# Probability-value products one head at a time, with high and low parts of the values side by side

## The chip, the cores and the metric

The kernel runs on all 8 cores of one Trainium2 chip. Each core computes the output for its own 128 tokens of a sequence of 1024; nothing is exchanged between cores. The metric is the device time of the slowest core in microseconds (us). Five engines of a core run their own instruction streams and wait for each other through semaphores: TensorE (PE) multiplies matrices, VectorE (DVE) and ScalarE (ACT) work element by element and can read PSUM, where PE leaves its results, GpSimd (POOL) works on SBUF alone, and SyncE (SP) starts the transfers from HBM.

## What is computed

A decoder block: a token mixer with three branches (a short convolution, forgetting attention, a longer convolution), cross-attention to a memory, and a feed-forward part, all in fp32. The change touches the forgetting attention, 16 heads of 64 channels:

```
def forgetting_attention(q, k, v, log_f):
    ...
    for i in range(T // Q_BLOCK):
        ...
        s = jnp.where(causal, s + decay, -jnp.inf)
        p = jax.nn.softmax(s, axis=-1)
        outs.append(jnp.einsum("bhqk,bkhd->bqhd", p.astype(v.dtype), v[:, :k_end]))
    return jnp.concatenate(outs, axis=1)
```

The last line, probabilities times values, is what changes. On a core it is one block of 128 queries against 1024 keys (padded and masked on the earlier cores).

## The kernel before

**Two parts of a number.** PE multiplies in a rounded format (fp32r). To keep fp32 accuracy, each operand is kept as a rounded high part (`hi`) and a remainder (`lo`), and a product is three matmuls: hi x hi, hi x lo, lo x hi (`PASSES`, L28). ACT makes the high part (`rounded`, L417, and `split_hi` for weights, L288), DVE the low part (`remainder`, L420, and `split_lo`, L294). Weight tiles of 128x1024 arrive by SP's transfers in `w_raw`; their low parts are made by DVE or by POOL, as `by_pool` (L104) says.

**Head pairs.** The attention runs over 8 pairs of heads (`PAIRS`). For pair e, PE does in this order: scores of the first head (`scores(e, 0)`, into `psum[2]`), queries of the next pair, scores of the second head (`psum[3]`), keys of the next pair, transposes of the two heads' probabilities (`prob_transposes`), values of the next pair, and then `outputs(e)`: probabilities times values. After that it transposes the next pair's values and computes the next pair's channels of the two convolution branches (`branch_c`, `branch_a`), whose results DVE sums and feeds to the convolutions. The second scores wait for `ab_ready`, DVE's sum of the last of these branch products (`a_y`, `branch_a_b`, L1231), because it lies in `psum[3]`. The first scores of the next pair wait for `o_lo`, since `outputs` leaves its result in `psum[2]`.

**The outputs.** `vh` holds the values (keys on the partitions, 8 blocks of 128 keys), high and low parts of both heads; `pt` holds the transposed probabilities. `outputs` (L611) multiplies, for each block j and each of the three passes, the 128 value channels of both heads (the stationary block) with the 256 probability columns of both heads: 24 matmuls of 256 columns, accumulated in `psum[2][:, 0:256]`. Only two quarters of the result are used: channels of head h (partitions 64h to 64h+63, `head(h)`) with the columns of head h. When the last has counted up `pv_done`, ACT rounds these quarters to `o_t[..., HI, :]` (L970 to L972, `o_hi`) and DVE computes the remainders to `o_t[..., LO, :]` (L1303 to L1305, `o_lo`). `o_t` is multiplied with a weight after all pairs (`T_OB`).

**What stands behind it on the engines.** The order on each engine is fixed by the code. ACT, after the two `o_t`: the high part of the next values (`values_hi`, waiting for PE's transposes), two weight tiles' high parts, the exponential of the convolution gate (`c_sig`), three more tiles. DVE, after its two `o_t`: a weight tile's low part, the low part of the values, the sums of the branch products with further tiles between them, up to `a_y` and then the maxima of the scores. POOL takes two tiles of each pair. In the last pair (e = 7) there is no next pair; ACT makes the first gate's sigmoid and a weight tile before `o_t`, and DVE goes on with the rest of the convolutions (`a_acc`, `u_acc`).

Of the kernel before, what the change touches and what calls it, by code (L numbers as in the profile page):

```python
# [17 lines left out]
P = 128  # L18
# [7 lines left out]
HI, LO = 0, 1  # L26
# [113 lines left out]
def build(nc, x, mem, wt, params, rows, pad, out):  # L140
    with ExitStack() as ctx:
# [35 lines left out]
        nmax = sb("nmax", [P, 2])  # L177
        prob_sum = sb("prob_sum", [P, 2])
        rsum = sb("rsum", [P, 2])


        with ExitStack() as s0:
# [33 lines left out]
        with ExitStack() as s3:  # L216
            xin = sb("xin", [P, TB, D], scope=s3)
            xn = sb("xn", [P, 2, D], scope=s3)
        kh = [sb(f"kh{h}", [P, 2, T], R32) for h in range(2)]
        vh = sb("vh", [P, 2, TB, P], R32)  # L220
        v_t = sb("v_t", [P, T])
        pt = sb("pt", [P, 2, TB, 2 * P], R32)
        qh = [sb(f"qh{h}", [P, 2, P], R32) for h in range(2)]
        prob = sb("prob", [P, 2, T])
        u_flat = u_acc[:, :, :].rearrange("p k t -> p (k t)")
# [17 lines left out]
        bias_rows, q_rows, rows_in = sems("bias_rows", "q_rows", "rows_in")  # L243
        q_ready, q_hi, q_lo, k_hi, k_lo, v_copied, v_trans, v_hi, v_lo = sems(
            "q_ready", "q_hi", "q_lo", "k_hi", "k_lo", "v_copied", "v_trans", "v_hi", "v_lo")
        s_ready, m_ready, e_ready, r_ready, p_ready, t_done, pt_hi, pt_lo, pv_done, o_hi, o_lo = sems(
            "s_ready", "m_ready", "e_ready", "r_ready", "p_ready", "t_done", "pt_hi", "pt_lo", "pv_done", "o_hi", "o_lo")
        conv_even, conv_odd, conv_done = sems("conv_even", "conv_odd", "conv_done")
        mean_ps, mean_done, xc_ready, sq_ready, var_ps, root_done, rstd_done, ln_ready = sems(
            "mean_ps", "mean_done", "xc_ready", "sq_ready", "var_ps", "root_done", "rstd_done", "ln_ready")  # L250
# [178 lines left out]
        def query_bank(e):  # L429
            return psum[1 if e else 2]  # L430

        def head_cols(h):
            return slice(h * P, (h + 1) * P)

        block_ctx = ctx.enter_context(nc.Block())

# [95 lines left out]
        def _(pe):  # L532
# [55 lines left out]
            def scores(e, h):  # L588
                pe.wait_ge(q_hi, 4 * e + 4)
                pe.wait_ge(q_lo, 2 * e + 2)  # L590
                pe.wait_ge(k_hi, 4 * e + 4)
                pe.wait_ge(k_lo, 2 * e + 2)
                pe.wait_ge(pad_in, 32)
                pe.wait_ge(rows_in, 64 * (e + 1))
                if h == 0:
                    if e:
                        pe.wait_ge(o_lo, 2 * e)
                    pe.wait_ge(ac_ready, e + 1)
                else:
                    pe.wait_ge(ab_ready, e + 1)  # L600
                for i, o in enumerate(halves(psum[2 + h])):
                    for plane, rows_used in ((STACK, slice(0, P)), (ROWS, slice(0, QK_ROWS))):
                        pe.matmul(o, qh[h][rows_used, plane, :], kh[h][rows_used, plane, i * HALF:(i + 1) * HALF],  # L603
                                  start=(plane == STACK), stop=(plane == ROWS and i == 0))
                pe.matmul(psum[2 + h][:, OWN:], ident_r[:, :], mask_r[:, :], start=False, stop=True).then_inc(s_ready, 1)
# [5 lines left out]
            def outputs(e):  # L611
                pe.wait_ge(pt_lo, 2 * e + 2)
                pe.wait_ge(v_lo, e + 1)
                for j in range(TB):
                    for a, b in PASSES:
                        last = pe.matmul(psum[2][:, 0:2 * P], vh[:, a, j, :], pt[:, b, j, :],  # L616
                                         start=(j == 0 and a == b), stop=(j == TB - 1 and a == LO))
                last.then_inc(pv_done, 1)


# [58 lines left out]
            def ready_b(k):  # L679
                if k == 0:  # L680
                    pe.wait_ge(g_added, 1)
                pe.wait_ge(o_lo, 2 * k + 2)
                if k == 7:
                    pe.wait_ge(conv_done, KD)
                    column_sums(psum[3][:, 0:P], u_acc, mean_ps)
# [165 lines left out]
        def _(act):  # L851
# [61 lines left out]

            def values_hi(e):
                act.wait_ge(v_trans, e + 1)
                rounded(act, vh[:, HI, :, :], by_block(psum[1]), v_hi)

            def gate_sigmoid(g, count):
                act.wait_ge(g_added, count)
# [23 lines left out]
            for e in range(PAIRS):  # L943
                for h in range(2):
                    if e + 1 == PAIRS:
                        splits.before(T_GB + 1 + h)
                    act.wait_ge(m_ready, 2 * e + h + 1)
                    if e:
                        act.wait_ge(t_done, 2 * e + h - 1)
                    act.activation(prob[:, h, :], psum[2 + h][:, :], ACT.Exp, bias=nmax[:, h:h + 1],  # L950
                                   accum_out=prob_sum[:, h:h + 1]).then_inc(e_ready, 1)
                if e + 1 < PAIRS:
                    queries_hi(e + 1)
                    keys_hi(e + 1)
                    keys_copy(e + 1)
                else:
                    splits.before(T_GB + KD - 1)
                for h in range(2):
                    act.wait_ge(t_done, 2 * e + h + 1)
                    if e:  # L960
                        act.wait_ge(pv_done, e)
                    rounded(act, pt[:, HI, :, head_cols(h)], by_block(psum[2 + h]), pt_hi)
                if e + 1 < PAIRS:
                    values_out(e + 1)
                else:
                    splits.before(T_GC + KD - 1)
                    gate_sigmoid(0, 1)
                if e + 1 == PAIRS:
                    splits.before(T_OB)
                act.wait_ge(pv_done, e + 1)  # L970
                for h in range(2):
                    rounded(act, o_t[head(h), e, HI, :], psum[2][head(h), head_cols(h)], o_hi)  # L972
                if e + 1 < PAIRS:
                    values_hi(e + 1)
                    gate_exp(e + 1)
# [152 lines left out]
        def _(v):  # L1128
# [41 lines left out]
            def values_lo(e):  # L1170
                splits.before(T_V[e])
                v.wait_ge(v_hi, e + 1)
                remainder(v, vh[:, LO, :, :], by_block(psum[1]), vh[:, HI, :, :], v_lo)

            def conv_taps(e, taps):

# [58 lines left out]
            def conv_a(e):  # L1235
# [11 lines left out]
                v.wait_ge(ab_ready, e + 1)  # L1247
                v.tensor_tensor(a_y[:, e, :], a_y[:, e, :], a_acc[:, :], ALU.mult).then_inc(y_ready, 1)

            splits.before(T_F)  # L1250
            queries_sum(0)
            v.wait_ge(c_hi, 1)
# [13 lines left out]
            for e in range(PAIRS):  # L1266
# [23 lines left out]
                    splits.before(T_GB + KD - 1)  # L1290
                for h in range(2):
                    v.wait_ge(pt_hi, 2 * e + h + 1)
                    remainder(v, pt[:, LO, :, head_cols(h)], by_block(psum[2 + h]), pt[:, HI, :, head_cols(h)], pt_lo)
                if e + 1 == PAIRS:
                    splits.before(T_GC)
                    gate_add(0, psum[0], 1, T_GB + KD)
# [3 lines left out]
                    splits.before(T_GC + KD - 1)  # L1300
                if e + 1 == PAIRS:
                    splits.before(T_OB)
                for h in range(2):  # L1303
                    v.wait_ge(o_hi, 2 * e + h + 1)
                    remainder(v, o_t[head(h), e, LO, :], psum[2][head(h), head_cols(h)], o_t[head(h), e, HI, :], o_lo)  # L1305
                if e + 1 < PAIRS:
                    values_lo(e + 1)
                    splits.before(T_C[e + 1])
# [301 lines left out]
```

## Time and profile before

| | |
|---|---|
| median of 3 runs | 682.4 us (680.82 to 683.35) |
| profiled execution, slowest core's span | 679.2 us (cores 670.1 to 679.2) |
| PE busy | 611.9 us, 90% |
| DVE busy | 536.4 us, 79% |
| ACT busy | 377.1 us, 56% |
| POOL busy | 211.5 us, 31% |
| value products (L616) | between 104.4 and 426 us of the span |

The profile is one execution on the slowest core. Times of rows are counted from the start of its span. A busy PE need not be at its peak, as matmuls are pipelined; for when one stage ends, the starts of the instructions behind it and the idle time before them, with the engine that released them, say more than shares of busy time.

### The profile page before, as it was taken

Reading aid. Unit: us, or ns where it says so; the run is one execution under the profiler, and the core shown is the slowest. Engines: PE = TensorE matmul, PEld = TensorE weight load, DVE = VectorE, ACT = ScalarE, POOL = GpSimd, SP = SyncE. Lnnn points to the kernel's source line nnn. Section 1 sums busy time; section 2 is a strip of 40 time slices with the busy share of each in tenths; the row PEclk is TensorE's granted clock in tenths of the full one; section 3 lists DMA queues with packets and bytes.
Section 4 is the critical chain, followed back from the end, with each engine's and each line's share of the span. In section 5 each row is a group of like instructions: output and inputs, shape, how many; then the busy total and the mean of one; then the engine's idle time right before and its main releaser. Section 6 shows DMA issues by size and latency. Waiting matters only on the chain.

```text
span 679.2 us, 8679 instructions; the slowest of 8 cores (670.1 to 679.2 us)
## 1 busy us (share of the span) xinstructions
PE 611.9 (90%) x3310; PEld 518.9 (76%) x3310; DVE 536.4 (79%) x743; ACT 377.1 (56%) x480; POOL 211.5 (31%) x124
## 2 busy tenths in 40 slices
PE   2999899999999999999999797687878998999995
PEld 1988789788897897888978785466656986777773
DVE  3727997958958969689587889789779756999986
ACT  5628654344534444545434464756485665877774
POOL 2224502203112021040120425535434322666652
PEclk9899899899998999989989989888979997999999
DMA  8812513315115143151241477995999954799991
GB/s 264 271 63 67 185 56 114 111 32 177 41 63 160 58 119 101 34 185 62 73 147 31 126 212 235 263 307 176 274 349 319 280 185 154 258 316 334 331 340 62
DMA packets 33529, 117.79 MB, mean 173 GB/s; under 512 B 4624, under 2 KB 4784, under 8 KB 33488
## 3 DMA queue, kind: packets, MB, share of 16 engines
q1 hardware_dynamic: 31104, 112.74, 52.2%
q0 software_dynamic: 2096, 3.83, 1.8%
q10 hardware_dynamic: 288, 0.68, 0.4%
q8 instruction: 26, 0.43, 0.3%
q14 instruction: 15, 0.12, 0.1%
HBM read 116.55 MB, written 0.52 MB: 172 GB/s over the span
## 4 chain that ended last, share of the span: by engine, by line
PE 53%; DVE 29%; DMA 8%; ACT 5%; issue 5%; SPq 0%; DVEq 0%; ACTq 0%
PE ps L319 26%; DVE w_lo L297 11%; PE ps L352 9%; DMA raw_more<-wt 6%; PE ps L336 5%; PE ps L411 4%; PE ps L616 3%; PE ps L333 3%; ACT w_hi L292 2%; DVE split_more L297 2%; DVE u_acc L1188 2%; DMA xin<-x 2%; PE ps L603 2%; DVE c_sig L1219 1%; DVE u_odd L1188 1%
## 5 line engine op out<-in xcount | busy, mean ns | idle before, releaser
L297 POOL TENSOR_TENSOR w_lo<-w_raw,w_hi 128x1024 fp32r<-128x1024 f32 x50 | 132.4, 2650 | 348.8 <-ACT w_hi L292 348.7
L319 PE MATMUL ps<-h_t,w_hi 128*128 128x512 f32 (+1 forms) x608 | 181.6, 385 | 0.0
L292 ACT ACTIVATE w_hi<-w_raw 128x1024 fp32r<-128x1024 f32 x138 | 142.7, 1053 | 34.0 <-PE ps L352 18.1
L297 DVE TENSOR_TENSOR w_lo<-w_raw,w_hi 128x1024 fp32r<-128x1024 f32 x88 | 127.7, 1459 | 19.1 <-ACT w_hi L292 18.7
L319 PEld LDWEIGHTS ps<-h_t,w_hi 128*128 128x128 f32 x608 | 113.1, 196 | 22.3 <-DVE h_t L421 0.3
L319 PE MATMUL ps<-h_t,w_lo 128*128 128x512 f32 (+1 forms) x304 | 115.4, 379 | 0.0
L336 PE MATMUL ps<-h_t,w_hi 128*128 128x256 f32 (+2 forms) x384 | 95.0, 321 | 1.4 <-DVE w_lo L297 0.9
L319 PEld LDWEIGHTS ps<-h_t,w_lo 128*128 128x128 f32 x304 | 59.4, 195 | 11.6
L333 PE MATMUL ps<-h_t,w_lo 128*128 128x128 f32 (+2 forms) x384 | 65.5, 252 | 0.0
L336 PEld LDWEIGHTS ps<-h_t,w_hi 128*128 128x128 f32 x384 | 60.2, 193 | 2.6 <-DVE w_lo L297 1.2
L333 PEld LDWEIGHTS ps<-h_t,w_lo 128*128 128x128 f32 x384 | 61.4, 190 | 0.0
L297 DVE TENSOR_TENSOR w_lo<-raw_more,w_hi 128x1024 fp32r<-128x1024 f32 x31 | 51.5, 1679 | 6.9 <-ACT w_hi L292 6.8
L292 ACT ACTIVATE w_hi<-raw_more 128x1024 fp32r<-128x1024 f32 x42 | 44.2, 1055 | 16.4 <-DMA raw_more<-wt 12.2
L1188 DVE SCALAR_TENSOR_TENSOR u_acc<-u_pad,par,u_acc 128x128 f32<-128x128 f32 x120 | 52.0, 434 | 0.0
L352 PE MATMUL ps<-w_hi,n_t 128*128 128x512 f32 x140 | 47.6, 403 | 3.0 <-DVE n_t L421 1.9
L950 ACT ACTIVATE prob<-ps,nmax 128x1024 f32<-128x1024 f32 x16 | 17.8, 1113 | 44.9 <-DVE nmax L1269 44.9
L1188 DVE SCALAR_TENSOR_TENSOR u_odd<-u_pad,par,u_odd 128x128 f32<-128x128 f32 x112 | 40.8, 364 | 0.0
L297 POOL TENSOR_TENSOR w_lo<-raw_more,w_hi 128x1024 fp32r<-128x1024 f32 x11 | 29.7, 2699 | 32.8 <-ACT w_hi L292 32.7
L421 DVE TENSOR_TENSOR o_t<-ps,o_t 64x128 fp32r<-64x128 f32 (+1 forms) x18 | 6.0, 333 | 41.6 <-ACT o_t L418 41.3
L352 PE MATMUL ps<-w_hi,h_t 128*128 128x512 f32 x92 | 32.9, 422 | 3.4 <-DVE w_lo L297 2.8
L352 PEld LDWEIGHTS ps<-w_hi,n_t 128*128 128x128 f32 x140 | 26.3, 188 | 10.8 <-DVE n_t L421 2.3
L603 PE MATMUL ps<-kh,qh 128*128 128x512 f32 x64 | 21.0, 456 | 14.1 <-DVE a_y L343 12.7
(226 smaller groups left out, 1104.4 us busy)
## 6 DMA issues: line engine op xcount, KB each, us to landing
w_raw<-wt SPq DMA_DIRECT2D x151, 512.0 KB, 5.1
raw_more<-wt SPq DMA_DIRECT2D x52, 512.0 KB, 8.4
xin<-x SPq DMA_DIRECT2D x8, 512.0 KB, 13.7
row<-rows POOLq DMA_DIRECT2D x5, 512.0 KB, 8.8
mem_in<-mem SPq DMA_DIRECT2D x2, 512.0 KB, 11.5
u_acc<-rows POOLq DMA_DIRECT2D x2, 512.0 KB, 8.2
row<-rows ACTq DMA_DIRECT2D x1, 512.0 KB, 7.2
res<-x SPq DMA_DIRECT2D x1, 512.0 KB, 15.0
```

Of the source, the lines that this page charges most:

```text
L292: act.activation(weights(n)[HI], raw(n), ACT.Copy).then_inc(w_hi_done, 1)
L297: eng.tensor_tensor(lo, raw(n), hi.bitcast(F32), ALU.subtract).then_inc(w_lo_p if by_pool(n) else w_lo_v, 1)
L319: last = pe.matmul(o, w[a][:, kd * P:(kd + 1) * P], moving(i, kd, b), start=(kd == 0 and a == b), stop=(kd == KD - 1 and a == LO))
L333: pe.matmul(out[:, 0:tokens], w[LO][:, block], moving(kd)[:, HI, :], start=False, stop=False)
L336: last = pe.matmul(both, w[HI][:, block], moving(kd), start=(kd == 0), stop=(kd == KD - 1))
L352: last = pe.matmul(o, stationary[a], w[b][:, c], start=(first and a == b), stop=(final and a == LO))
L411: last = pe.transpose(ps[:, c0 + k * P:c0 + (k + 1) * P], src[:, k * P:(k + 1) * P], ident[:, :])
L603: pe.matmul(o, qh[h][rows_used, plane, :], kh[h][rows_used, plane, i * HALF:(i + 1) * HALF], start=(plane == STACK), stop=(plane == ROWS a ...
L616: last = pe.matmul(psum[2][:, 0:2 * P], vh[:, a, j, :], pt[:, b, j, :], start=(j == 0 and a == b), stop=(j == TB - 1 and a == LO))
L950: act.activation(prob[:, h, :], psum[2 + h][:, :], ACT.Exp, bias=nmax[:, h:h + 1], accum_out=prob_sum[:, h:h + 1]).then_inc(e_ready, 1)
L1188: ins = v.scalar_tensor_tensor(acc, src, w, acc, ALU.mult, ALU.add)
L1219: v.reciprocal(c_sig[:, :], c_sig[:, :]).then_inc(sig_step, 1)
```

## The change

`vh` is laid out as block, head, part, channel, and `pt` as block, head, part, query. The stationary block of a matmul is now one head's 64 high and 64 low channels side by side, and the moving block its 128 high and 128 low probability columns. So `outputs` runs over the two heads and 8 blocks: 16 matmuls of 256 columns, into two ranges of 256 columns of `psum[2]`. Each range then holds four part products (the low x low product is new), on two halves of the partitions and two halves of the columns.

They are added by DVE in a new function, `outputs_sum`, into a new SBUF tile `o_f` (128x128, head h on the partitions of `head(h)`): for each head a reduction over the two column halves on the other head's partitions, then two additions of the column halves on its own partitions; six instructions, each counting up `o_step`. ACT then rounds `o_f` to the high part of `o_t` in one instruction of 128 partitions, waiting for the sixth step, and DVE computes one remainder. The first scores of the next pair wait for `o_step`, and the weight product behind the pairs for `o_lo` of one count a pair.

```diff
-        vh = sb("vh", [P, 2, TB, P], R32)
+        vh = sb("vh", [P, TB, 2, 2, DH], R32)
...
-        pt = sb("pt", [P, 2, TB, 2 * P], R32)
+        pt = sb("pt", [P, TB, 2, 2, P], R32)
...
+        O_STEPS = 6
...
-                        pe.wait_ge(o_lo, 2 * e)
+                        pe.wait_ge(o_step, O_STEPS * e)
...
-                for j in range(TB):
-                    for a, b in PASSES:
-                        last = pe.matmul(psum[2][:, 0:2 * P], vh[:, a, j, :], pt[:, b, j, :],
-                                         start=(j == 0 and a == b), stop=(j == TB - 1 and a == LO))
+                for h in range(2):
+                    for j in range(TB):
+                        last = pe.matmul(psum[2][:, h * 2 * P:(h + 1) * 2 * P],
+                                         vh[:, j, h, :, :].rearrange("p s c -> p (s c)"),
+                                         pt[:, j, h, :, :].rearrange("p s t -> p (s t)"),
+                                         start=(j == 0), stop=(j == TB - 1))
...
-                act.wait_ge(pv_done, e + 1)
-                for h in range(2):
-                    rounded(act, o_t[head(h), e, HI, :], psum[2][head(h), head_cols(h)], o_hi)
+                act.wait_ge(o_step, O_STEPS * (e + 1))
+                rounded(act, o_t[:, e, HI, :], o_f[:, :], o_hi)
...
+            def outputs_sum(e):
+
+                v.wait_ge(pv_done, e + 1)
+                if e:
+                    v.wait_ge(o_hi, e)
+                for h in range(2):
+                    both = psum[2][:, h * 2 * P:(h + 1) * 2 * P].rearrange("p (s t) -> p t s", s=2)
+                    v.tensor_reduce(o_f[head(h), :], both[head(1 - h), :, :], AX.X, ALU.add).then_inc(o_step, 1)
+                for s in range(2):
+                    for h in range(2):
+                        v.wait_ge(o_step, O_STEPS * e + 2 * s + h + 1)
+                        c = slice((2 * h + s) * P, (2 * h + s + 1) * P)
+                        v.tensor_tensor(o_f[head(h), :], psum[2][head(h), c], o_f[head(h), :], ALU.add).then_inc(o_step, 1)
...
-                for h in range(2):
-                    v.wait_ge(o_hi, 2 * e + h + 1)
-                    remainder(v, o_t[head(h), e, LO, :], psum[2][head(h), head_cols(h)], o_t[head(h), e, HI, :], o_lo)
+                outputs_sum(e)
+                v.wait_ge(o_hi, e + 1)
+                remainder(v, o_t[:, e, LO, :], o_f[:, :], o_t[:, e, HI, :], o_lo)
```

DVE in pair 0, from the low parts of the probabilities (`pt`) on; a row is a line of code, the operation, output and inputs, the shape of the output, and the semaphores it waits for. Before:

```order
L421 TENSOR_TENSOR pt<-ps,pt 128x8x128 [waits pt_hi] x2
L421 TENSOR_TENSOR o_t<-ps,o_t 64x128 [waits o_hi] x2
L297 TENSOR_TENSOR w_lo<-w_raw,w_hi 128x1024 [waits w_hi_done]
L421 TENSOR_TENSOR vh<-ps,vh 128x1024 [waits v_hi]
L343 TENSOR_REDUCE u_pad<-ps 128x160 [waits gemm_done]
```

After (the helpers' lines are numbered 2 higher):

```order
L423 TENSOR_TENSOR pt<-ps,pt 128x8x128 [waits pt_hi] x2
L1262 TENSOR_REDUCE o_f<-ps 64x128 [waits pv_done]
L1262 TENSOR_REDUCE o_f<-ps 64x128
L1267 TENSOR_TENSOR o_f<-ps,o_f 64x128 [waits o_step] x4
L423 TENSOR_TENSOR o_t<-o_f,o_t 128x128 [waits o_hi]
L299 TENSOR_TENSOR w_lo<-w_raw,w_hi 128x1024 [waits w_hi_done]
L423 TENSOR_TENSOR vh<-ps,vh 128x16x64 [waits v_hi]
```

DVE no longer waits first for ACT but for PE; six sums stand ahead of the remainder, and nothing else has moved.

ACT at the same place. Before:

```order
L912 ACTIVATE v_t<-ps 128x1024 [waits gemm_done]
L418 ACTIVATE o_t<-ps 64x128 [waits pv_done]
L418 ACTIVATE o_t<-ps 64x128
L418 ACTIVATE vh<-ps 128x1024 [waits v_trans]
L292 ACTIVATE w_hi<-w_raw 128x1024 [waits gemm_done,w_loaded0]
L292 ACTIVATE w_hi<-w_raw 128x1024 [waits gemm_done,w_loaded1]
L926 ACTIVATE c_sig<-c_sig 128x160 [waits cg_ready]
```

After:

```order
L918 ACTIVATE v_t<-ps 128x1024 [waits gemm_done]
L420 ACTIVATE o_t<-o_f 128x128 [waits o_step]
L420 ACTIVATE vh<-ps 128x16x64 [waits v_trans]
L294 ACTIVATE w_hi<-w_raw 128x1024 [waits gemm_done,w_loaded0]
L294 ACTIVATE w_hi<-w_raw 128x1024 [waits gemm_done,w_loaded1]
L932 ACTIVATE c_sig<-c_sig 128x160 [waits cg_ready]
```

One rounding stands where two stood, and it waits for DVE's steps in place of PE's products; `vh` and the tiles are queued behind it as before.

## Rows read from the trace of the kernel before

**Rows 1.** The list of cores: span and mean granted TensorE clock.
```profile
core 0: 679.2 us, clock 0.953
...
core 6: 678.2 us, clock 0.961
```

**Rows 2.** The chain that ended last, in order of time: start us, us, what.
```profile
194.34 2.87 PE ps L616 x24
...
204.32 1.05 ACT w_hi L292
...
212.18 1.75 PE ps L603 x4
...
239.17 2.87 PE ps L616 x24
...
282.46 2.87 PE ps L616 x24
```

**Rows 3.** Who waited for whom: us in total, times, longest us.
```profile
PE ps L603 <- DVE a_y L343: 12.7, 7, 3.7
```

**Rows 4.** Timeline of PE: start, us, instructions [idle us before, releaser].
```profile
212.18 1.75 PE L603 MATMUL ps<-kh,qh 128*128 128x512 f32 x4 [1.49 <-DVE a_y L343]
```

**Rows 5.** Timeline of ACT behind the value products.
```profile
197.25 0.57 ACT L418 ACTIVATE o_t<-ps 64x128 fp32r<-64x128 f32 x2 [1.85 <-PE ps L616]
198.12 1.02 ACT L418 ACTIVATE vh<-ps 128x1024 fp32r<-128x1024 f32 x1 [0.31 <-PE ps L411]
```

**Rows 6.** Timeline of POOL, the same stretch.
```profile
200.17 2.39 POOL L297 TENSOR_TENSOR w_lo<-w_raw,w_hi 128x1024 fp32r<-128x1024 f32 x1 [28.63 <-ACT w_hi L292]
```

**Rows 7.** Timeline of DVE, the same stretch.
```profile
197.55 0.61 DVE L421 TENSOR_TENSOR o_t<-ps,o_t 64x128 fp32r<-64x128 f32 x2 [6.50 <-ACT o_t L418]
198.19 1.23 DVE L297 TENSOR_TENSOR w_lo<-w_raw,w_hi 128x1024 fp32r<-128x1024 f32 x1
...
201.35 2.29 DVE L297 TENSOR_TENSOR w_lo<-w_raw,w_hi 128x1024 fp32r<-128x1024 f32 x1 [0.28 <-ACT w_hi L292]
```

**Rows 8.** Groups of DVE by form: count | busy us, mean ns | idle us.
```profile
L421 DVE TENSOR_TENSOR kh<-ps,kh 64x1024 fp32r<-64x1024 f32 x16 | 19.6, 1223 | 0.5
...
L421 DVE TENSOR_TENSOR pt<-ps,pt 128x1024 fp32r<-128x1024 f32 x16 | 18.8, 1219 | 0.2
...
L421 DVE TENSOR_TENSOR o_t<-ps,o_t 64x128 fp32r<-64x128 f32 x16 | 4.6, 289 | 41.2 <-ACT o_t L418 40.9
...
L343 DVE TENSOR_REDUCE a_y<-ps 128x128 f32<-128x256 f32 x8 | 3.3, 418 | 0.0
```

**Rows 9.** Timeline of DVE, low parts of keys and probabilities.
```profile
231.40 2.48 DVE L421 TENSOR_TENSOR kh<-ps,kh 64x1024 fp32r<-64x1024 f32 x2
233.90 2.36 DVE L421 TENSOR_TENSOR pt<-ps,pt 128x1024 fp32r<-128x1024 f32 x2
```

**Rows 10.** Groups of ACT by form.
```profile
L418 ACT ACTIVATE qh<-q_f 64x128 fp32r<-64x128 f32 x32 | 9.9, 309 | 12.0 <-DVE q_f L343 11.4
```

**Rows 11.** Stretches: busy us (instructions) of PE, PEld, DVE, ACT, POOL; granted clock, DMA, GB/s.
```profile
212.20:219.00 6.80, 6.80 (x23) 5.48 (x24) 5.41 (x8) 3.36 (x5) 2.41 (x4) 0.75 0.61 159
390.20:397.00 6.80, 6.75 (x17) 5.40 (x18) 4.13 (x4) 1.83 (x2) 0.00 (x0) 0.51 0.70 180
194.20:239.00 44.80, 43.31 (x251) 37.97 (x250) 34.89 (x67) 20.28 (x27) 7.18 (x6) 0.96 0.32 95
239.00:282.30 43.30, 41.79 (x251) 36.80 (x250) 34.90 (x67) 20.27 (x27) 7.20 (x6) 1.00 0.34 98
```

**Rows 12.** Timelines of DVE, ACT and POOL behind the last pair's products.
```profile
431.06 0.60 DVE L421 TENSOR_TENSOR o_t<-ps,o_t 64x128 fp32r<-64x128 f32 x2
...
434.01 2.75 DVE L1244 SCALAR_TENSOR_TENSOR a_acc<-a_pad,par,a_acc 128x128 f32<-128x128 f32 x2
...
430.37 2.95 ACT L292 ACTIVATE w_hi<-w_raw 128x1024 fp32r<-128x1024 f32 x3
...
431.50 4.72 POOL L297 TENSOR_TENSOR w_lo<-w_raw,w_hi 128x1024 fp32r<-128x1024 f32 x2 [2.47 <-ACT w_hi L292]
```

More of the change, by code:

```diff
@@ L179, in build @@
         rsum = sb("rsum", [P, 2])
+        o_f = sb("o_f", [P, P])
         with ExitStack() as s0:
@@ L245, in build @@
             "q_ready", "q_hi", "q_lo", "k_hi", "k_lo", "v_copied", "v_trans", "v_hi", "v_lo")
-        s_ready, m_ready, e_ready, r_ready, p_ready, t_done, pt_hi, pt_lo, pv_done, o_hi, o_lo = sems(
-            "s_ready", "m_ready", "e_ready", "r_ready", "p_ready", "t_done", "pt_hi", "pt_lo", "pv_done", "o_hi", "o_lo")
+        s_ready, m_ready, e_ready, r_ready, p_ready, t_done, pt_hi, pt_lo, pv_done, o_step, o_hi, o_lo = sems(
+            "s_ready", "m_ready", "e_ready", "r_ready", "p_ready", "t_done", "pt_hi", "pt_lo", "pv_done", "o_step",
+            "o_hi", "o_lo")
         conv_even, conv_odd, conv_done = sems("conv_even", "conv_odd", "conv_done")
@@ L430, in query_bank, with value_planes @@
             return psum[1 if e else 2]
-        def head_cols(h):
-            return slice(h * P, (h + 1) * P)
+        def value_planes(ps):
+            return ps[:, :].rearrange("p (k h c) -> p k h c", k=TB, h=2)
+        O_STEPS = 6
         block_ctx = ctx.enter_context(nc.Block())
@@ L681, in ready_b @@
                     pe.wait_ge(g_added, 1)
-                pe.wait_ge(o_lo, 2 * k + 2)
+                pe.wait_ge(o_lo, k + 1)
                 if k == 7:
@@ L915, in values_hi @@
                 act.wait_ge(v_trans, e + 1)
-                rounded(act, vh[:, HI, :, :], by_block(psum[1]), v_hi)
+                rounded(act, vh[:, :, :, HI, :], value_planes(psum[1]), v_hi)
             def gate_sigmoid(g, count):
@@ L961, in _ @@
                         act.wait_ge(pv_done, e)
-                    rounded(act, pt[:, HI, :, head_cols(h)], by_block(psum[2 + h]), pt_hi)
+                    rounded(act, pt[:, :, h, HI, :], by_block(psum[2 + h]), pt_hi)
                 if e + 1 < PAIRS:
@@ L1172, in values_lo @@
                 v.wait_ge(v_hi, e + 1)
-                remainder(v, vh[:, LO, :, :], by_block(psum[1]), vh[:, HI, :, :], v_lo)
+                remainder(v, vh[:, :, :, LO, :], value_planes(psum[1]), vh[:, :, :, HI, :], v_lo)
             def conv_taps(e, taps):
@@ L1292, in _ @@
                     v.wait_ge(pt_hi, 2 * e + h + 1)
-                    remainder(v, pt[:, LO, :, head_cols(h)], by_block(psum[2 + h]), pt[:, HI, :, head_cols(h)], pt_lo)
+                    remainder(v, pt[:, :, h, LO, :], by_block(psum[2 + h]), pt[:, :, h, HI, :], pt_lo)
                 if e + 1 == PAIRS:
```

## The prediction

> **What bounds the kernel now.** I read the views in this order: the list of cores, the chain of waits in order of time, who waits for whom, and then the timelines of one head pair engine by engine. The slowest core is core 0 [rows 1]; the sum below is made against its span of 679.2 us, and the median of the runs, 682.4, lies 3.2 above that for what stands around the program. In the chain [rows 2] the reader is to see a beat: the value products of L616 start at 194.34, at 239.17 and at 282.46, so one pair takes 44.83 or 43.29 us, and seven such steps (pair 0 to pair 7) make up nearly half of the span. Between 212.18 (scores of the second head) and the end of L616 the chain stays on PE: keys, probability transposes, values, outputs. But from 204.32 to 212.18 it is on ACT and DVE. In the list of waits [rows 3] the reader sees the place where it returns: PE stands idle before the second scores in seven pairs, released by DVE's `a_y` sum, 1.49 us in the pair shown [rows 4] and 3.7 at most, in the last pair, which has no next queries to fill the time. So a beat has two halves. From `a_y` to the last value product PE sets the time. From there to the next `a_y` a relay of ACT, POOL and DVE sets it, and PE has 1.49 us to spare.
>
> That relay starts with ACT. After the last value product at 194.34 + 2.87 = 197.21, ACT rounds the two halves of `o_t` (197.25, 0.57 us together), then rounds `vh` at 198.12 [rows 5], for which PE's eight transposes had to be there. Behind `vh` ACT makes two `w_hi` tiles, the first for POOL, which starts its `w_lo` at 200.17 and holds it for 2.39 us [rows 6]. DVE's own `w_lo` at 201.35 takes 2.29 us where the one at 198.19 took 1.23: it ends 1.08 after POOL does [rows 6, 7], so DVE waits there for POOL, and what DVE did earlier has about 1 us of slack. Then come `c_sig`, ACT's exponential, `w_hi` at 204.32, and so on to `a_y`. Whatever moves the start of ACT's `vh` moves the whole relay.
>
> **The change, part by part.** *Value products.* 24 matmuls of 256 columns become 16 of 256 columns, with as many weight loads as matmuls in both. 24 take 2.87 us [rows 2], 0.1196 each, so a pair's last product comes 8 x 0.1196 = **0.96 us earlier**. The start does not move: the probabilities wait for nothing new.
>
> *The sum on DVE.* New, after the last product: two reductions of 64x128 out of 64x256, then four additions of 64x128, then ACT's rounding of 128x128, then DVE's remainder. The nearest rows are `a_y` (128x128 out of 128x256, 0.418 us) and the old remainder of `o_t` (64x128, 0.289 us) [rows 8]. What stands between such instructions is the question. The two `kh` remainders, which read and write different halves of the partitions, take 2.48 us together where one takes 1.223: 0.03 us apart. The two `pt` remainders, which stay on the same partitions, take 2.36 where one takes 1.219: they overlap by 0.08 [rows 8, 9]. The six sums alternate between head 0 and head 1, that is between the halves of the partitions, as the `kh` pair does, so I take 0.03 apart: 2 x 0.418 + 4 x 0.289 + 5 x 0.03 = **2.14 us**. Were they to overlap as `pt` does, it would be 1.59; were each as long as the reduction, 2.66. These are the ends of the range. The Trainium skill, "VectorE: DVE Perf Modes", section "Two Vector instructions with no wait between them", says that an instruction is held until all earlier ones have finished where an input or the output starts in another quarter of the partitions than the last one read or written in that memory; by that rule all six are held and the sum would be 2.14, without it 1.59. The trace agrees with it: 0.03 apart for `kh`, overlap for `pt`.
>
> *ACT's wait.* ACT used to wait for the products and now waits for the sixth sum, with `vh` queued right behind. Its rounding, now one instruction of 128 columns out of SBUF, is nearest to `qh` at 0.309 us [rows 10] (the old one out of PSUM was at most 0.57 / 2 = 0.28). With three handovers of 0.03 (PE to DVE, DVE to ACT, ACT to its next), `vh` starts 2.14 + 0.31 + 0.09 = 2.54 us after the last product. Before, it started 198.12 - 197.21 = 0.91 after. The relay therefore gets 1.63 us longer and begins 0.96 earlier: **+0.67 us in each pair**, 7 x 0.67 = **+4.7 us** (from 7 x 0.12 = 0.9 to 7 x 1.19 = 8.3 by the ends above). The transposes of `v` are not late: PE does them behind the products, and they come 0.96 earlier.
>
> *What is covered.* DVE's busy time grows by 7 instructions less 2, but DVE sits idle 6.50 us before its old remainder [rows 7], and behind it the 1 us of slack at POOL's tile takes up the 0.9 by which its next tile comes later. PE goes on meanwhile with the convolution and gate products of the next pair; it reaches the second scores 0.96 earlier and only waits longer there. The wider result uses both ends of one bank of `psum[2]`; the branch products use the other. The new layouts of `vh` and `pt` cost nothing as far as rows show: a `pt` remainder, written in runs of 128, takes 1.219 us and unbroken runs of the same length cost no less.
>
> *TensorE's clock.* PE's wait before the second scores grows from 1.49 to 1.49 + 0.96 + 0.67 = 3.12 us. In the step from 194 the granted clock was 0.96 and the step took 44.83 us; in the step from 239 it was 1.00 and 43.29 us [rows 2, 11]. The loss lies behind the wait: 0.75 was granted from 212.2 to 219, part of it at 1.2 GHz. So a fall costs 1.5 us, and it does not come in every pair yet. With twice the wait I expect it in all. Core 0 has one pair left to lose, the second slowest, core 6 [rows 1], should have about two; part of the slow time will lie in the longer wait. I take **+1.0 us** for the slowest core, from 0 to 3.
>
> *The last pair.* Here the sums come after DVE's tile, at 431.06 instead of two remainders. They end at 433.2, ACT rounds until 433.6, and its next three `w_hi`, which began at 430.37, begin 3.2 later. POOL's two tiles from 431.50 follow them; DVE's `a_acc`, which these two blocked (2.75 us for the second and third), then run before them and give most of this back; but DVE's later tile gets POOL's second one in its way [rows 12]. I put **+1.2 us**, an estimate between 0 (all given back) and 2.3 (one POOL tile more in the way, 4.72 / 2).
>
> *Sum.* 4.7 + 1.0 + 1.2 = 6.9; 679.2 + 6.9 = 686.1 for the profiled execution, and with the 3.2 above it **689.3 us**.
>
> **The rivals.** *A: PE is the bound, and the saved matmuls arrive.* 8 pairs x 0.96 = 7.7 gives 674.7 us. For it: the chain gives PE most of a beat. Against it: the wait of 1.49 us before the second scores in every pair [rows 3, 4]; only a shorter relay could use the earlier end.
>
> *B: the six sums overlap.* If the alternation of the partition halves costs nothing, the sums take 1.59 us, the relay changes by 0.12 a pair, and 0.9 + 1.0 + 0.4 gives 684.7, no difference that a measurement of this kernel can tell, which needs about 0.5%. For it: each sum depends on the one two before it, not on its neighbour. Against it: the `kh` rows. It decides from about 1.75 us for the six: below that the loss is under 2 us over all pairs.
>
> *C: a longer fall of the clock for each wait.* For it: behind the longest of the waits, 3.7 us before the last pair's second scores at 390 [rows 3], the clock granted over the next 6.8 us was 0.51, where it was 0.75 behind the wait of 1.49 [rows 11]. With waits of 3.12 the half clock may last twice as long in each pair. Seven times another 1.5 would add up to 10: 699 us. Against it: part of the slow time would then lie in the wait itself, and 3.12 is still short of 3.7.
>
> *D: the tail swallows the delay.* The stages after the pairs wait for weight loads in places; if the loads run ahead by as much as the pairs are late, up to 5 of the 6.9 us vanish: 684.5. Against it: loads are issued when tiles come free, and so are late with the work.
>
> **How the numbers follow.** Forecast 0.60, A 0.05, B 0.14, C 0.10, D 0.11. The forecast's own range is 685.5 to 693. To leave out no more than 2 in 10 the range takes in B and D below, and above the upper end of the sums without C: 682.5 to 695.5. Slower by over 0.5% (above 685.8): most of the forecast, C and a little of D, 0.72; within 0.5%: most of B and D and the edge of the forecast, 0.23; faster 0.05.
>
> **What would show it.** In the changed kernel: 16 products in 1.91 us; the six sums in about 2.1 us from the first start to the last end, each starting only when the one before has ended; ACT's `vh` about 2.5 us after the last product; PE's idle time before the second scores near 3.1 us with `a_y` as releaser; beats of 45.5 us, with the granted clock below 1.00 in every one. The prediction is wrong if the sums start before their neighbours end (B), if the idle time of PE stays near 1.5 (A), if single beats exceed 46.5 us (C), or if the beats are longer as said and the span is not (D).

## The result, and the profile after

The changed kernel takes 692.98 us (median of 4 runs, 692.15 to 694.54) against 681.61 us beside it (4 runs, 680.68 to 683.35): the ratio is 1.0163, with a 95% interval from 1.0125 to 1.0201. It is slower by 11.4 us; the forecast was 6.9. All ratios here compare fast runs of a kernel with fast runs of the kernel before on the same chip; in some of these, most of them of experiments 2, 6, 7 and 8, cores of a die still ran at a granted clock of 0.91 to 0.94, which widens the intervals. The experiments ran on several chips, so their medians are not compared across groups, and the ratios are.

The list of cores, after:

```profile
core 4: 681.3 us, clock 0.954
...
core 7: 692.7 us, clock 0.952
```

The slowest core is now core 7; its rows follow. The chain that ended last, by engine, from the pages of the kernel before and of the changed one:

```profile
PE 53%; DVE 29%; DMA 8%; ACT 5%; issue 5%; SPq 0%; DVEq 0%; ACTq 0%
PE 44%; DVE 39%; DMA 7%; issue 5%; ACT 5%; SPq 0%; ACTq 0%; DVEq 0%
```

DVE has a larger part in it. The changed kernel's chain in order of time, where it answers to [rows 2] (start us, us, what):

```profile
245.56 1.93 PE ps L620 x16
...
247.51 0.43 DVE o_f L1262
...
249.38 0.31 DVE o_f L1267
...
249.71 0.32 ACT o_t L420
...
253.13 2.30 DVE w_lo L299
...
263.97 1.71 PE ps L607 x4
...
290.95 1.93 PE ps L620 x16
...
309.36 2.04 PE ps L607 x4
...
337.61 1.92 PE ps L620 x16
```

A step is now 290.95 - 245.56 = 45.39 us, and the next 46.66. The first half of a step, from the products to the second scores, was 212.18 - 194.34 = 17.84 us; it is 18.41 in both steps here. The second half was 26.99 us where the clock fell; it is 26.98 in the first step and 28.25 in the second. So the new work on the relay costs 0.57 us a step, and something else costs another 1.27 us in some steps, in a half in which PE does nothing new.

The relay itself stands on three timelines behind the products, against [rows 5 to 7]. DVE's, with the six sums and the tile that meets POOL's:

```profile
247.51 0.88 DVE L1262 TENSOR_REDUCE o_f<-ps 64x128 f32<-64x256 f32 x2 [5.71 <-PE ps L620]
248.42 1.25 DVE L1267 TENSOR_TENSOR o_f<-ps,o_f 64x128 f32<-64x128 f32 x4
...
253.05 2.38 DVE L299 TENSOR_TENSOR w_lo<-w_raw,w_hi 128x1024 fp32r<-128x1024 f32 x1
```

The timeline of ACT there, with the rounding and the values' high part:

```profile
249.71 0.31 ACT L420 ACTIVATE o_t<-o_f 128x128 fp32r<-128x128 f32 x1 [3.07 <-DVE o_f L1267]
249.92 1.01 ACT L420 ACTIVATE vh<-ps 128x1024 fp32r<-128x1024 f32 x1
```

The timeline of POOL, the first of its two tiles in the pair:

```profile
251.96 2.39 POOL L299 TENSOR_TENSOR w_lo<-w_raw,w_hi 128x1024 fp32r<-128x1024 f32 x1 [29.67 <-ACT w_hi L294]
```

The six sums run from 247.51 to 249.67, 2.16 us, none starting before the one ahead of it has ended. ACT's `vh` starts 249.92 - 247.49 = 2.43 us after the last product, where it was 0.91. POOL's tile follows, and DVE's tile again ends 1.08 us after POOL's (255.43 and 254.35).

Who waited for whom, against [rows 3]:

```profile
PE ps L607 <- DVE a_y L345: 20.7, 7, 4.8
```

The wait before the second scores is 2.65 us in a pair (2.66 in the timeline at 263.97), and 4.8 in the last. Two stretches behind such waits, and two whole steps, against [rows 11] (the last three columns are granted clock, DMA share, GB/s):

```profile
245.40:290.80 45.40, 42.62 (x244) 37.07 (x243) 36.43 (x72) 19.84 (x26) 7.19 (x6) 0.96 0.27 94
290.80:337.40 46.60, 43.82 (x243) 38.05 (x242) 36.43 (x72) 19.84 (x26) 7.17 (x6) 0.93 0.28 91
263.90:271.00 7.10, 7.03 (x24) 5.67 (x25) 5.58 (x8) 3.49 (x6) 2.42 (x4) 0.76 0.41 150
309.40:316.40 7.00, 7.00 (x19) 5.56 (x20) 5.31 (x8) 3.36 (x5) 2.41 (x4) 0.56 0.37 144
```

Behind the same wait of 2.65 us the clock granted over the next 7 us is 0.76 in one step and 0.56 in the next: the fall to 1.2 GHz lasts nearly twice as long. That is the 1.27 us.

**All eight cores.** The slowest core changed, so the sum is better made over all of them. From the starts of the value products on each core's timeline, a mean over the eight cores, in us:

| | before | after | difference |
|---|---|---|---|
| start of the first value products | 105.7 | 105.4 | -0.3 |
| six steps, pair 0 to pair 6 | 266.2 | 275.5 | +9.3 |
| seventh step, to pair 7 | 52.9 | 52.6 | -0.3 |
| pair 7's products to the first column sums (L676 after) | 22.2 | 24.4 | +2.2 |
| from there to the end | 227.7 | 228.4 | +0.7 |
| span | 674.7 | 686.4 | +11.7 |

Nearly all of it lies in the six regular steps and the last pair. The table below counts how often and how long the clock fell in these 6 x 8 = 48 steps; the experiments are read on it, and its kernels are described with them. A fall shows as a granted clock of 0.96 over the whole step, a long fall as 0.93. A step without a fall takes 43.3 us before and 43.84 after (the filled kernel below shows it), one with a fall about 1.5 more, one with a long fall 2.5 to 3.0 more. The wait is that of nearly all 48 steps (two of the changed kernel have 2.07).

| kernel | PE's wait before the second scores, us | no fall | fall | long fall | six steps, us |
|---|---|---|---|---|---|
| before | 1.49 | 15 | 33 | 0 | 266.2 |
| after | 2.65 | 0 | 27 | 21 | 275.5 |
| after, values first | 2.40 | 1 | 38 | 9 | 270.0 |
| after, wait half filled | 1.51 | 38 | 10 | 0 | 265.0 |
| after, wait filled | 0.34 | 48 | 0 | 0 | 263.0 |
| before, third pass left out | 1.50 | 12 | 36 | 0 | 261.0 |
| before, wait filled | 0.36 | 48 | 0 | 0 | 259.7 |
| late rounding | 1.72 | 8 | 40 | 0 | 263.0 |
| late rounding, wait filled | 0.57 | 48 | 0 | 0 | 255.3 |

### The profile page after: what moved, and what is told of

It reads as the page before. It is cut to its first block, busy times and chain, and to the rows that moved or that the text cites. A ratio compares the mean times of both kernels' runs of the same rounds, so it can differ in the third digit from the quotient of the medians.

```text
span 692.7 us, 8590 instructions; the slowest of 8 cores (681.3 to 692.7 us)
## 1 busy us (share of the span) xinstructions
PE 608.0 (88%) x3246; PEld 514.9 (74%) x3246; DVE 556.7 (80%) x783; ACT 374.0 (54%) x472; POOL 214.5 (31%) x124
## 4 chain that ended last, share of the span: by engine, by line
PE 44%; DVE 39%; DMA 7%; issue 5%; ACT 5%; SPq 0%; ACTq 0%; DVEq 0%
PE ps L321 26%; DVE w_lo L299 16%; PE ps L354 8%; PE ps L413 3%; DVE split_more L299 2%; DVE u_acc L1193 2%; DMA raw_more<-wt 2%; DMA w_raw<-wt 2%; ACT w_hi L294 2%; DMA xin<-x 2%; PE ps L620 2%; PE ps L607 2%; DVE vh L423 1%; DVE o_f L1267 1%; DVE c_sig L1224 1%
## 5 line engine op out<-in xcount | busy, mean ns | idle before, releaser
L294 ACT ACTIVATE w_hi<-w_raw 128x1024 fp32r<-128x1024 f32 x138 | 142.0, 1053 | 32.6 <-PE ps L354 22.5
L299 DVE TENSOR_TENSOR w_lo<-w_raw,w_hi 128x1024 fp32r<-128x1024 f32 x88 | 132.8, 1518 | 15.5 <-ACT w_hi L294 15.3
L321 PEld LDWEIGHTS ps<-h_t,w_hi 128*128 128x128 f32 x608 | 114.6, 199 | 22.5
L321 PEld LDWEIGHTS ps<-h_t,w_lo 128*128 128x128 f32 x304 | 59.9, 197 | 11.7
L299 DVE TENSOR_TENSOR w_lo<-raw_more,w_hi 128x1024 fp32r<-128x1024 f32 x31 | 57.2, 1864 | 4.4 <-ACT w_hi L294 4.4
L299 POOL TENSOR_TENSOR w_lo<-raw_more,w_hi 128x1024 fp32r<-128x1024 f32 x11 | 32.6, 2968 | 32.4 <-ACT w_hi L294 32.4
L607 PE MATMUL ps<-kh,qh 128*128 128x512 f32 x64 | 22.5, 484 | 22.1 <-DVE a_y L345 20.7
L1262 DVE TENSOR_REDUCE o_f<-ps 64x128 f32<-64x256 f32 x16 | 6.8, 422 | 34.1 <-PE ps L620 33.8
```

The source lines that it names most:

```text
L294: act.activation(weights(n)[HI], raw(n), ACT.Copy).then_inc(w_hi_done, 1)
L299: eng.tensor_tensor(lo, raw(n), hi.bitcast(F32), ALU.subtract).then_inc(w_lo_p if by_pool(n) else w_lo_v, 1)
L321: last = pe.matmul(o, w[a][:, kd * P:(kd + 1) * P], moving(i, kd, b), start=(kd == 0 and a == b), stop=(kd == KD - 1 and a == LO))
```

## The experiments

**What is in dispute.** Theory: the relay of ACT, POOL and DVE behind the products is 0.57 us longer in each step, and the longer wait that this leaves on PE lets the clock fall more often and for longer. Rivals: the sums or the relay alone cost the time; the shorter products are worth nothing in any case; the last pair carries the loss.

**1. PE's wait filled, relay as late as before.** Idle matmuls, whose result nobody reads, stand where PE would wait.

```diff
                 scores(e, 0)
                 if e + 1 < PAIRS:
                     queries(e + 1)
+                for _ in range(10 if e + 1 < PAIRS else 18):
+                    pe.matmul(psum[0][:, 0:HALF], ident_r[:, :], h_t[:, 0, HI, 0:HALF], start=True, stop=True)
                 scores(e, 1)
```

> The changed kernel with idle matmuls in PE's wait before the second scores: 10 matmuls of 512 columns into psum[0] (18 in the last pair), whose result nobody uses; they take about 2.3 of the 2.65 us. Theory (relay plus clock): the granted clock stays 1.00 over the pairs, beats become 45.39 - 1.55 = 43.85 us, all seven of them, and the time falls by about 13 us to 678 to 681. Rival (the falls of the clock cost nothing more than before, only the relay counts): at most the 3.9 us of the relay are at stake and are not touched here, so 692 to 694.

Measured: 677.71 us, ratio 0.995 [0.9933, 0.9967]. Three steps of it (columns as above):

```profile
152.80:196.60 43.80, 43.35 (x253) 37.63 (x252) 36.42 (x72) 19.82 (x26) 7.18 (x6) 1.00 0.30 97
196.60:240.50 43.90, 43.41 (x254) 37.64 (x254) 36.42 (x72) 19.81 (x26) 7.19 (x6) 1.00 0.30 97
240.50:284.30 43.80, 43.31 (x253) 37.62 (x252) 36.43 (x72) 19.82 (x26) 7.21 (x6) 1.00 0.29 97
```

and from its chain:

```profile
153.00 1.92 PE ps L620 x16
171.40 1.17 PE ps L607 x4
196.83 1.92 PE ps L620 x16
```

The first half of a step is 18.40 us, as late as after the change; the second is 25.43, without a fall. Work that computes nothing makes the kernel 2.1% faster (0.995 / 1.0163 = 0.979), and faster than the kernel before. So the falls cost the changed kernel 275.5 - 263.0 = 12.5 us over six steps; how much of this is new, the next run shows.

**2. The same filling in the kernel before**, five idle matmuls (14 in the last pair).

> The kernel before with 5 idle matmuls of 512 columns in PE's wait of 1.5 us ahead of the second scores (14 in the last pair). Theory (the falls of the clock behind this wait cost 1.5 us each, already before the change): granted clock 1.00 in the pairs, all beats 43.3, time 672 to 676. Rival (the clock falls for another reason than this wait, or the idle matmuls delay the scores): time within 2 us of the kernel before.

Measured: 673.48 us, ratio 0.9884 [0.9825, 0.9944]; its chain:

```profile
148.55 2.87 PE ps L616 x24
166.41 1.18 PE ps L603 x4
191.84 2.87 PE ps L616 x24
```

Steps of 43.29 us, in halves of 17.86 and 25.43. With the clock at full speed in both kernels the change therefore still costs 43.84 - 43.29 = 0.55 us a step, 263.0 - 259.7 = 3.3 us over six; that is the relay alone. The falls cost 266.2 - 259.7 = 6.5 us before and 12.5 after. Of the 9.3 us by which the six steps grew, 6.0 are the clock's and 3.3 the relay's. The two fillings ran on different chips, but the six filled steps of the changed kernel came out at 263.0 or 263.1 in four runs on three chips.

**3. Half the filling**, to give PE the wait of before while the relay stays late.

```diff
+                for _ in range(5 if e + 1 < PAIRS else 18):
+                    pe.matmul(psum[0][:, 0:HALF], ident_r[:, :], h_t[:, 0, HI, 0:HALF], start=True, stop=True)
```

> The changed kernel with 5 instead of 10 idle matmuls ahead of the second scores in pairs 0 to 6 (18 in the last pair, as in the full filling), so that PE's wait of 2.65 us is cut to about 1.5, the size that it had before the change, while the relay stays as late as it is. If the length of PE's idle stretch sets how far the clock falls: no step of 46.7 us is left; single steps stay at 45.39 and others reach 43.84, in about the mixture of the kernel before, the wait is 1.5 us, and the time lies between the changed kernel and the full filling, 683 to 687 us (ratio 1.003 to 1.009). If the later relay itself brings the longer falls: steps of 46.7 stay and the time is 690 to 693.

Measured: 678.74 us, ratio 0.9977 [0.996, 0.9994]. Who waited for whom, on its slowest core:

```profile
PE ps L607 <- DVE a_y L345: 9.7, 7, 1.5
```

and two steps of core 5, one with a fall and one without:

```profile
149.20:194.60 45.40, 43.73 (x249) 37.86 (x248) 36.43 (x72) 19.82 (x26) 7.19 (x6) 0.96 0.28 94
194.60:238.40 43.80, 42.17 (x249) 36.68 (x248) 36.43 (x72) 19.82 (x26) 7.18 (x6) 1.00 0.30 97
```

No step of 46.7 us is left with the relay as late as ever, so the late relay by itself does not bring the long falls; what PE does in that time decides. The time was expected between 683 and 687, and was lower, at 678.74: a wait of 1.51 us gives 10 falls in 48 steps here, and one of 1.49 gave 33 before. The wait's length is not all that decides; what else does stays open.

**4. The shorter products alone.** The kernel before with 16 products: the pass with the values' low part is left out, so the output is less exact.

```diff
-                    for a, b in PASSES:
-                        last = pe.matmul(psum[2][:, 0:2 * P], vh[:, a, j, :], pt[:, b, j, :],
-                                         start=(j == 0 and a == b), stop=(j == TB - 1 and a == LO))
+                    for b in range(2):
+                        last = pe.matmul(psum[2][:, 0:2 * P], vh[:, HI, j, :], pt[:, b, j, :],
+                                         start=(j == 0 and b == HI), stop=(j == TB - 1 and b == LO))
```

> The kernel before with 16 value products per pair instead of 24, and nothing else: the third pass (low part of the values with the high part of the probabilities) is left out, so part of the computation is missing. It shows what the shorter products are worth by themselves. Theory: PE's half of each beat gets 0.96 us shorter, the relay and PE's wait of 1.49 stay, beats 43.87 (42.3 without a fall of the clock), time 674 to 676. Rival (shorter products only lengthen PE's wait, the relay does not begin with them): time within 2 us of the kernel before, PE's wait 2.45.

Measured: 673.44 us, ratio 0.9894 [0.9869, 0.9918]. Its chain:

```profile
192.69 1.91 PE ps L616 x16
209.57 1.18 PE ps L603 x4
```

The first half is 16.88 us, 0.96 below 17.84, and the wait is 1.50 us: the relay starts with the last product and passes the gain on in full. The saved matmuls are worth 7 us; the sums behind them take it back.

**5. ACT's values ahead of the rounding.** In pairs 0 to 6 ACT no longer holds `vh` back until the sums are done.

```diff
+                if e + 1 < PAIRS:
+                    values_hi(e + 1)
                 act.wait_ge(o_step, O_STEPS * (e + 1))
                 rounded(act, o_t[:, e, HI, :], o_f[:, :], o_hi)
                 if e + 1 < PAIRS:
-                    values_hi(e + 1)
                     gate_exp(e + 1)
```

> The changed kernel with two instructions of ScalarE swapped in pairs 0 to 6: the high part of the next values (vh) first, then the rounding of o_t that waits for DVE's sixth sum. All sums and all products stay. Theory (the relay): the loss comes from vh standing in line behind o_t. vh should start 0.9 us after the last product as before the change, beats should fall from 45.39 to about 44.5 us, PE's wait before the second scores from 2.65 to about 1.8, and with it most of the beats of 46.7; time about 682 to 684, level with the kernel before. Rival (the sums cost what they cost as added DVE work, wherever ScalarE stands): time stays near 693.

Measured: 685.92 us, ratio 1.0071 [1.0048, 1.0095]. The timeline of ACT, core 4:

```profile
198.60 1.03 ACT L420 ACTIVATE vh<-ps 128x1024 fp32r<-128x1024 f32 x1 [1.76 <-PE ps L413]
199.92 0.31 ACT L420 ACTIVATE o_t<-o_f 128x128 fp32r<-128x128 f32 x1 [0.29 <-DVE o_f L1268]
200.13 1.99 ACT L294 ACTIVATE w_hi<-w_raw 128x1024 fp32r<-128x1024 f32 x2
```

The timelines of DVE and POOL, the same core:

```profile
200.47 1.22 DVE L299 TENSOR_TENSOR w_lo<-w_raw,w_hi 128x1024 fp32r<-128x1024 f32 x1
...
201.26 2.68 POOL L299 TENSOR_TENSOR w_lo<-w_raw,w_hi 128x1024 fp32r<-128x1024 f32 x1 [28.52 <-ACT w_hi L294]
```

It gives back 0.62 us a step and 12 of the 21 long falls, 0.9% or about 6 us in all by the two ratios, for moving one call. The expectation had the wait at 1.8 us and a time level with the kernel before; the wait is 2.40 and the time 0.7% above it. The first half of a step is 17.79 us (240.56 to 258.35 in the chain), as short as the 17.84 before the change, so what stays of the loss in the regular steps is the clock's: 47 of 48 steps have a fall, where 33 had. That the first half is not shorter still, by the 0.96 us that the products save, is put down to two things, which were not tested one by one: `w_hi` for POOL still stands behind the rounding, and DVE's tile (200.47 to 201.69), pushed behind the sums, overlaps POOL's, which takes 2.68 us instead of 2.39.

**6. The rounding late on both engines.** ACT does `vh`, both `w_hi`, then `o_t`; DVE does its tile ahead of the sums, and the remainder of `o_t` behind the convolution's first sum; in the last pair the sums stand ahead of the tile.

```diff
+                if e + 1 < PAIRS:
+                    values_hi(e + 1)
+                    splits.before(T_C[e + 1] + 1)
                 act.wait_ge(o_step, O_STEPS * (e + 1))
                 rounded(act, o_t[:, e, HI, :], o_f[:, :], o_hi)
...
+                if e + 1 < PAIRS:
+                    splits.before(T_V[e + 1])
                 outputs_sum(e)
...
                     values_lo(e + 1)
                     splits.before(T_C[e + 1])
                     branch_c_val(e + 1)
+                v.wait_ge(o_hi, e + 1)
+                remainder(v, o_t[:, e, LO, :], o_f[:, :], o_t[:, e, HI, :], o_lo)
```

> The changed kernel with its sums, but in another order: ScalarE takes vh and the two weight tiles behind it first and rounds o_t after them; DVE makes its first weight tile of the relay ahead of the sums (it is idle there) and the remainder of o_t behind the values and the first branch sum; in the last pair the sums stand ahead of the weight tile. Theory (only what stands in the relay costs; the sums themselves are free): POOL's tile starts 2.95 us after the last product as in the kernel before, the whole 0.96 us of saved products is kept, beats 43.9 (42.3 without a fall of the clock), PE's wait 1.5, time 674 to 676. Rival (the DVE work of the sums delays the relay in any order): beats 44.5 to 45, time 681 to 686.

Measured: 681.86 us (10 runs, the fastest 674.94), ratio 0.9965 [0.9918, 1.0012], which cannot be told from 1; 674 to 676 was expected. In the chain of the profiled execution, of 676.22 us, the halves are:

```profile
281.09 1.91 PE ps L620 x16
298.19 1.17 PE ps L607 x4
325.17 1.91 PE ps L620 x16
```

17.10 and 26.98: the first half is now 0.74 us shorter than before the change (the expectation had the whole 0.96), but with a wait of 1.72 us 40 of 48 steps have a fall, where 33 had. So the time saved in the first half is in part lost in the second.

**7. Late rounding with the wait filled**, five idle matmuls (14 in the last pair).

> Both repairs together: the order of the run with the late rounding, and 5 idle matmuls in PE's wait (14 in the last pair). Theory: beats 42.3 us with the clock at 1.00, time 666 to 669, faster than either kernel. Rival (without the falls the relay or the loads become the bound): 672 or more.

Measured: 667.67 us, ratio 0.9833 [0.9756, 0.9909], faster than both kernels. Its chain:

```profile
235.45 1.91 PE ps L620 x16
252.56 1.17 PE ps L607 x4
277.99 1.91 PE ps L620 x16
```

17.11 and 25.43, a step of 42.54 us at full clock, against 43.29 in the kernel before with its wait filled (experiment 2, the same chip, ratio 0.9884). So with neither the late relay nor the clock in the way the shorter products bring 0.75 of their 0.96 us a step.

**8. The last pair: sums ahead of DVE's tile.** Once in the changed kernel, twice in the filled one.

```diff
+                outputs_sum(e)
                 if e + 1 == PAIRS:
                     splits.before(T_OB)
-                outputs_sum(e)
```

> The changed kernel with one move in the last pair: DVE makes the six sums before the weight tile that it waits for there, not behind it. Theory: ScalarE's rounding and its three tiles no longer start 3 us late, DVE's second gate sum comes about 2 us sooner, time 690.5 to 691.5. Rival (the stages behind the pairs swallow it): 692 to 694.

> The changed kernel with 10 idle matmuls in PE's wait and with the last pair's sums ahead of DVE's weight tile: against the run with idle matmuls alone (0.995 of the kernel before) it shows what the last pair's order is worth when the clock does not blur it. Theory: about 1.6 to 2 us less, ratio 0.992 to 0.993, and 19.7 instead of 21.3 us from the last pair's last product (counted as before the change) to the first column sums. Rival (the stages behind swallow it): ratio 0.995.

> The same filling, and in the last pair the six sums ahead of DVE's w_lo tile, once more. If that order costs what the marks of the last pair say (from the last product to the first column sums 20.7 us against 22.3): 1 to 1.6 us below the filling alone, a ratio lower by 0.002. If the tail takes it up: the same ratio as the filling alone.

> The changed kernel with PE's wait filled (10 idle matmuls, 18 in the last pair), once more, beside the two other kernels of this group: steps of 43.84 us at full clock on every core, ratio 0.993 to 0.997.

Measured: 1.0157 [1.0107, 1.0207] in the changed kernel; 0.9968 [0.9914, 1.0022] and 0.9964 [0.9951, 0.9978] in the filled one, whose repetition without the move gave 0.9971 [0.9955, 0.9987] on the chip of the latter. The mean from the last pair's products to the first column sums falls from 24.4 to 22.8 us, and in the filled kernel from 23.5 and 23.1 to 22.8 and 22.5, but the time does not follow by an amount that these intervals can tell (a ratio 0.002 to 0.003 lower was expected of the first filled run). So the last pair holds about 2 us of the sum, and that these reach the time is not shown.

## Why the prediction was right and wrong

**The direction, and 689.3 against 692.98.** Slower was forecast and it is slower, inside the range; but 6.9 us were forecast and 11.4 came. The clock's term was mis-sized by 5 us, outside its own bounds of 0 to 3, so the total lies between the forecast and rival C (699). That it still falls inside the range is partly luck: the upper end was drawn without C, and C came in part.

**Value products: as forecast.** 16 products take 1.91 us, 0.96 earlier, and experiment 4 shows the gain by itself, 1.06%.

**The sums: as forecast.** 2.14 us were worked out, 2.16 measured; reductions of 0.422 and additions of 0.289, each starting only when its neighbour had ended. Rival B is out. The Trainium skill, "VectorE: DVE Perf Modes", section "Two Vector instructions with no wait between them", has a Vector instruction wait for all earlier ones when an input or its output starts in another quarter of the partitions than the last one read or written in that memory; the trace agrees (2.16 us, where overlap would give 1.59).

**ACT's wait: +0.67 us a step forecast, +0.55 measured.** `vh` starts 2.43 us after the last product, not 2.54, because ACT's next instruction starts before its short rounding has ended (249.71 + 0.31 against 249.92). Over six steps this is 3.3 us where 6 x 0.67 = 4.0 was forecast. Experiments 1 and 2 isolate it: with the clock full in both, it is all that is left in the regular steps.

**What is covered: held on DVE, missed on PE.** DVE's tile still ends 1.08 us after POOL's [rows 6, 7], so DVE's added instructions cost nothing beyond the sums themselves. Experiment 5 shows that this cover was thin: with ACT faster, DVE's first tile and POOL's collided. The Trainium skill, "SBUF — State Buffer", section "Who interferes with whom", says that a VectorE instruction with two SBUF inputs contends with a GpSimd instruction that reads SBUF, and that the port pair which they share is an exclusive lock; the 2.68 us of POOL's tile and the 2.38 of DVE's here, against 2.39 and 1.22 alone, agree.

PE, which was to go on meanwhile and wait only at the second scores, has a second wait. Two like pairs of matmuls from its timeline:

```profile
254.04 0.82 PE L338 MATMUL ps<-h_t,w_hi 128*128 128x260 f32 x2
...
254.87 0.46 PE L338 MATMUL ps<-h_t,w_hi 128*128 128x260 f32 x2
```

The first pair waits inside for POOL's tile, which now ends at 254.35; the profile shows this releaser in 46 of 48 steps, and in none before. From the transposes to the wait at the second scores PE takes 14.00 us (247.31 to 261.31) where it took 13.64 (197.05 to 210.69). So that wait is 1.49 + 1.52 - 0.36 = 2.65 us and not the 3.12 that was forecast (1.52 is 2.43 - 0.91, the later `vh`).

**TensorE's clock: the step that failed.** I put +1.0 us, from 0 to 3, "Core 0 has one pair left to lose". Measured over the cores: 12.5 - 6.5 = +6.0 us in the six steps; on the two slowest cores themselves, core 0 before and core 7 after, 274.8 - 267.5 less the relay's 3.3 = +4.0. Two errors lie in it. First, only the pairs without a fall were counted as something to lose, and on one or two cores; on all cores 15 of 48 steps were left, and all of them went, 15 x 1.5 / 8 = 2.8 us a core. Second, a fall was priced at 1.5 us whatever the wait. 21 steps have a long fall, 1.0 to 1.4 us more each, 21 x 1.3 / 8 = 3.4 us a core. This is rival C, in 21 of 48 steps instead of all. The rows for it were there: 0.51 behind the wait of 3.7 us against 0.75 behind 1.49 [rows 11]. I gave it 0.10 with the reason that 3.12 is short of 3.7; 2.65 was enough in nearly half of the steps. Nor did much of the slow time lie in the longer wait: the clock was 0.88 over the wait from 306.7 to 309.4, and 0.56 from there to 316.4. By the prediction's own last lines, single beats over 46.5 us speak for C, and there they are, up to 46.8. The forecast's own sign, a granted clock below 1.00 in every beat, came as well.

**The last pair: right in sum, by luck.** The seventh relay and the last pair were put at 0.67 + 1.2 = 1.9 us; measured -0.3 + 2.2 = +1.9 over the cores, of which single ones lie between 20.6 and 25.0 us in that last stretch before and between 22.8 and 25.7 after. The split was other than forecast: the seventh step does not grow, and on ACT's timeline in that stretch tiles wait for their transfers, 2.92 us at 430.99 on core 7. That the one hides the other was not tested.

**D, the tail swallows the delay: no.** From the first column sums to the end it is 228.4 against 227.7. (Its time adds up to 684.3, not 684.5.) **A: no**, as the relay follows the last product (experiment 4); the products would arrive only with the order of experiment 7.

The sum, then: relay +3.3, clock +6.0, last step and last pair +1.9, the rest (start and tail) +0.4, which is the +11.7 of the mean span within rounding.

## What to carry to other kernels

Before crediting an earlier end of one engine's work, ask what now stands between that end and the next engine's first instruction: here 0.96 us saved on PE bought 2.16 us of sums and one rounding in the head of ACT's queue, in front of work that had nothing to do with them. Where TensorE waits in every turn of a loop, price the wait twice, as a delay and as a fall of the clock, with the longer falls behind longer waits as a case of its own, and count the turns on all cores. A wait that can't be removed can be filled with idle matmuls: it gave 1.2% to the kernel before, 2.1% to the changed one. The fill has to be tried, as the same wait left behind five idle matmuls brought far fewer falls than one without them.

## What the runs showed of the hardware that was not expected

- The same wait of 2.65 us is followed by falls of two lengths: 0.76 and 0.56 of the clock granted over the next 7 us, steps of 45.39 and 46.4 to 46.8 us, on most cores in turn. Why they alternate is open.
- Waits of nearly the same length, 1.49 to 1.51 us, brought a fall in 33 and 36 of 48 steps without idle matmuls ahead of them, and in 10 with five of them (experiment 3). Which difference between these kernels does it was not tested.
- Filling the wait on the eight cores raised the granted clock in the steps to 1.00, and it stayed there for all 48 steps in each kernel whose wait was filled down to 0.34 to 0.57 us. The Trainium skill, "TensorE: Matmul & The Clock Gate", section "HAM oscillation — how this bites in real kernels", describes a loop that waits in each turn and starts each turn at the low clock, with a loop order that keeps PE warm as the remedy; the changed kernel's steps agree (43.84 us filled, 45.39 and more in nearly all unfilled ones).
